# A decoder trunk with routed experts: the tokens of the next expert turned by VectorE, and expert weights laid over the partitions in quarters

## Chip, cores and metric

The kernel runs on one core of one Trainium2 chip. The metric is the device time of one execution in microseconds (us), as a median of several. The profiled execution is one of its own, and its trace gives the rows below.

## What is computed

The input is x, 256 tokens of 1024 features in float32. Two layers follow, and a last RMSNorm. Layer 0 is sliding-window attention (16 heads, window 128, sinks) and a dense SwiGLU of 2816. Layer 1 is stick-breaking attention and a SwiGLU of experts. Cut to the part that matters here:

```python
D_MODEL, SEQ, N_EXPERTS, TOP_K, EXPERT_DIM = 1024, 256, 8, 2, 3584

def swiglu(h, w_gate, w_up, w_down):
    return (jax.nn.silu(h @ w_gate) * (h @ w_up)) @ w_down

def moe_swiglu(h, router, w_gate, w_up, w_down):
    t = h.reshape(B * S, D)
    logits = (t @ router).astype(jnp.float32)
    top_vals, top_idx = lax.top_k(logits, TOP_K)
    gates = jax.nn.softmax(top_vals, axis=-1)
    combine = jnp.sum(jax.nn.one_hot(top_idx, N_EXPERTS) * gates[..., None], axis=1)
    out = jnp.zeros_like(t)
    for e in range(N_EXPERTS):
        out = out + combine[:, e:e + 1] * swiglu(t, w_gate[e], w_up[e], w_down[e])
    return out.reshape(B, S, D)
```

An expert is used by a part of the tokens only, and the kernel multiplies its weights with those alone.

## The kernel before

The span has two halves. The first 390 us or so are the two attentions and the dense SwiGLU, which the change leaves as they are. The rest is the expert loop: one *item* for each of the eight experts. An item takes up to 96 tokens (`CAP`, three chunks of `QUAD` = 32); if some expert had more tokens than that, further passes of eight items would follow, and with these inputs there are none: the trace has eight items.

**Weights.** An expert has 16 tiles of gate and up (8 of each, 128 of the 1024 rows of features by 3584 columns, 1792 KB) and four parts of down, each in two loads. They go through eight slots of SBUF, tile m into slot m mod 8 (`expert_loads`, L759). SP issues them in order; each waits until TensorE has done with the tile eight places earlier (`load_used`). The semaphore of a slot counts 16 for each DMA, and TensorE waits for the counts of `LANDED`. A tile of gate or up is one DMA over 128 partitions (L771). A part of down is a DMA of 1536 KB and one of 256 KB in each of its two slots.

**TensorE, one item** (`item`, L2309). First gate: for each tile t, 24 products of 448 columns, four at a time, each in its own group of 32 columns of the array, with weights `gathered[:, t, 32 tokens]`. Here `gathered` holds the item's tokens turned, feature on the partition: tile t holds features 128t to 128t + 127. Then `slot_sums("next")`, a small product that says which token is in which slot of the next item. Then up, like gate. Then down (`expert_down`, L2280), four parts j, each seven steps with three chunks and four products of 256 columns. After part 1 of down come eight transposes (`transposed_rows`, L2228): the rows of the next item's tokens, which have been gathered as rows, are turned into two banks of PSUM.

**The other engines, one item.** ScalarE applies silu to gate's six banks (L1150), then copies half of the turned rows from PSUM to `gathered` (L1145), then copies the down product (L1154, L1156). VectorE waits until the last scatter has landed, spreads the slots of the present item over the four groups of 32 partitions in 12 copies (L1630), works out the rows of the scatter (L1632 to L1637), makes the next placement matrix (`choose`, L1616), which TensorE needs for `slot_sums("next")`, copies its result (L1643, L1644), then multiplies gate by up and turns the product in blocks of 32x32, once for each of six banks (L1649, L1652), and copies the other half of the turned rows (L1624). GpSimd issues one indirect DMA that gathers 96 rows of 1024 features from `h_dram` into `h_rows` (L868), and after down three indirect DMAs that add the result, 128 rows of 256 features each, to `sum_dram` (L879).

**Before the loop** the first item's tokens aren't gathered by DMA but by TensorE, as a product of `h` with the placement matrix (`first_gather`, L2209), and copied by ScalarE and VectorE. The tail adds the last item's sums to x, applies the last norm and stores.

Engines are kept in order by semaphores alone. A bank of PSUM has one for full and one for free; the planner (`plan`, L193) only counts the uses of each bank.

Of the kernel before, what the change touches and what calls it, by code (L numbers as in the profile page):

```python
# [6 lines left out]
F32 = mybir.dt.float32  # L7
# [35 lines left out]
LOADS = 2 * DT + 2 * GROUPS  # L43
LANDED = (16, 32, 64)
PASSES = -(-SEQ // CAP)
# [147 lines left out]
def plan():  # L193
# [104 lines left out]
USES, FILLS, FREES = plan()  # L298
IN_LOOP = {"g", "u", "y", "next", "gather"}

# [29 lines left out]
def build(nc, a):  # L330

    ctx = ExitStack()
    with ctx:  # L333
# [52 lines left out]
        token = sb("token", [P, TB, 3])  # L386
        next_slots = sb("next_slots", [P, 3])
        slot_sum = sb("slot_sum", [P, CHUNKS, 3])
        slot_spare = sb("slot_spare", [P, CHUNKS])
        slot_row = [sb(f"slot_row{c}", [P, 1], I32) for c in range(CHUNKS)]  # L390
        slot_token = sb("slot_token", [P, CHUNKS])
        next_token = sb("next_token", [P, 1], I32)
        n_items = sb("n_items", [P, 1], I32)
# [92 lines left out]
        sum_dram = nc.dram_tensor("sum_dram", [(SEQ + CAP) * GROUPS, OUT], F32)  # L486

        def sum_rows(r0, r1):
            return sum_dram[r0 * GROUPS:r1 * GROUPS, :].rearrange("(r q) n -> r (q n)", q=GROUPS)

# [3 lines left out]
        scattered = sem("scattered")  # L494
        hidden_ready = sem("hidden_ready")
        x_added = sem("x_added")
        place_back_ready = sem("place_back_ready")
# [187 lines left out]
        def _(sp):  # L685
# [73 lines left out]
            def expert_loads(e, i):  # L759
                for m in range(LOADS):  # L760
                    if m >= SLOTS:
                        load_used(sp, m - SLOTS, 0 if i is None else i)
                    elif i is None:
                        slot_clear(m)
                    else:
                        load_used(sp, m - SLOTS + LOADS, i - 1)
                    slot, arrived = slots[m % SLOTS], load_full[m % SLOTS]
                    if m < 2 * DT:
                        kind, t = ("gate", "up")[m // DT], m % DT
                        src = a["moe_w_" + kind][0][bass.ds(e, 1), t * P:(t + 1) * P, :].rearrange("o d f -> (o d) f")  # L770
# [13 lines left out]
                    if part == 0:  # L784
                        sp.dma_start(slot[:, SLOT - HALF:SLOT], half).then_inc(arrived, 16)
# [28 lines left out]
        def _(pool):  # L814
# [40 lines left out]
            for tb in range(TB):  # L855
                pool.wait_ge(h_ready, (tb + 1) * DH)
                rows = slice(tb * P, (tb + 1) * P)
                pool.dma_start(h_dram[rows, :], h[:, tb, :]).then_inc(h_stored, 16)
                pool.dma_start(sum_rows(tb * P, (tb + 1) * P), x[:, tb, :]).then_inc(summed, 16)
# [33 lines left out]
        def _(act):  # L893
# [248 lines left out]

            def gathered_part(name, i=None):
                b = full(act, (name, 0), i)
                freed(nc.scalar.copy(gathered[:, 0:4, :], b[:, 0:4 * CAP].rearrange("p (t s) -> p t s", t=4)), (name, 0))  # L1145
# [11 lines left out]

            gathered_part("first gather")
            act.wait_ge(items_ready, 1)
# [17 lines left out]
        def _(dve):  # L1177
# [443 lines left out]

            def gathered_part(name, i=None):
                b = full(dve, (name, 1), i)
                freed(V.tensor_copy(gathered[:, 4:8, :], b[:, 0:4 * CAP].rearrange("p (t s) -> p t s", t=4)), (name, 1))  # L1624
# [61 lines left out]
            choose_weights(slice(0, 1))  # L1686
            gathered_part("first gather")
            b = full(dve, "first slots")
            steps.mark(V.tensor_copy(next_slots[0:CAP, :], b[0:CAP, 0:3]))
            steps.settle()  # L1690
            freed(V.tensor_copy(next_token[0:CAP, :], b[0:CAP, 0:1]), "first slots")
            dve.wait_ge(items_ready, 1)
# [38 lines left out]
        def _(pe):  # L1731
# [475 lines left out]


            def first_gather():  # L2209

                for q in range(2):
                    pe.wait_ge(h_ready, TB + 1 + q)
                    b = begin(pe, ("first gather", q))
                    for n in range(4):
                        for tb in range(TB):
                            t = 4 * q + n
                            ins = mm(b[:, n * CAP:(n + 1) * CAP], h[:, tb, t * P:(t + 1) * P], place[:, tb, :],
                                     tb == 0, tb == TB - 1)
                    filled(ins, ("first gather", q))

            def transposed_rows(i):

                pe.wait_ge(rows_gathered, i * 16 + 16)
                for q in range(2):
                    b = begin(pe, ("gather", q), i)
                    for n in range(4):
                        t = 4 * q + n
                        ins = nc.tensor.transpose(b[:, n * CAP:(n + 1) * CAP], h_rows[:, t * P:(t + 1) * P], ident[0:CAP, 0:CAP])  # L2228
                    filled(ins, ("gather", q))

            def quad(j):
                return slice(j * QUAD, (j + 1) * QUAD)

# [46 lines left out]
            def expert_down(i):  # L2280
                for j in range(GROUPS):
# [36 lines left out]
            def last_scattered(i):  # L2318
                pe.wait_ge(place_back_ready, 1)
                for q in range(2):  # L2320
                    taken(pe, ("gather", q), i)
                for tb in range(TB):
# [15 lines left out]
            for e in range(E - 1):  # L2338
                item(e)
            with pe.Fori(E - 1, items) as i:  # L2340
# [23 lines left out]
```

## Time and profile before

| | |
|---|---|
| median of 3 runs | 1289.89 us (1289.84 to 1290.16) |
| profiled execution | 1289.03 us |
| its span in the trace | 1287.3 us |
| TensorE busy with products | 1272.7 us (99%) |
| VectorE, ScalarE, GpSimd busy | 384.4, 246.8, 64.6 us |
| bytes moved by DMA | 429.29 MB |

The span runs from the first to the last instruction of the trace; the execution's own time is 1.7 us longer. PE is TensorE's products, PEld its loads of weights, DVE is VectorE, ACT ScalarE, POOL GpSimd, SPq the queue of SyncE, which issues the loads. A float32 product stands in the trace as two records. The ends of products are modelled from a pipeline, so that a busy TensorE needn't run at its peak.

### The profile page before, as it was taken

To read this page: it belongs to the slowest core of one execution; us is meant where nothing else is said; L and a number is where in the kernel's file an instruction comes from. 1 tells how busy PE (TensorE), PEld (TensorE's weight loads), DVE (VectorE), ACT (ScalarE), POOL (GpSimd) and SP (SyncE) were. 2 spreads that over 40 slices of the span, in tenths; PEclk is the share of its full clock that TensorE was granted. 3 is DMA by queue.
4 is the path that set the end of the run, shared out by engine and by line. 5 is a ranking of instruction groups with operands and counts; after the bars stand their busy time and mean duration, and the time that the engine had idled before them with its cause. 6 is when DMAs were issued, how large, how long until landed. Compare 5 with 4: busy or idle time off the path is not lost.

```text
span 1287.3 us, 30974 instructions
## 1 busy us (share of the span) xinstructions
PE 1272.7 (99%) x14108; PEld 744.9 (58%) x14108; DVE 384.4 (30%) x666; ACT 246.8 (19%) x367; POOL 64.6 (5%) x64
## 2 busy tenths in 40 slices
PE   9999999999999999999999999999999999999997
PEld 7888888888785455336435534633543453364354
DVE  6976766568753120111102012010201201110022
ACT  6774443454631100100010010001001001000102
POOL 3000000000100001000100100010010010001001
PEclk9999999999999999999999999999999999999999
DMA  9645653754259999999999999999999999999991
GB/s 319 222 147 197 206 182 122 231 192 163 74 204 396 411 412 427 411 392 421 409 404 413 412 414 397 421 412 402 413 410 407 408 421 410 401 417 406 403 382 47
DMA packets 105690, 429.29 MB, mean 333 GB/s; under 512 B 5990, under 2 KB 42576, under 8 KB 89184
## 3 DMA queue, kind: packets, MB, share of 16 engines
q1 hardware_dynamic: 100336, 417.70, 82.3%
q0 software_dynamic: 4816, 8.59, 2.6%
q8 instruction: 111, 1.82, 0.5%
q10 hardware_dynamic: 416, 1.09, 0.2%
q14 instruction: 11, 0.09, 0.0%
HBM read 421.05 MB, written 6.31 MB: 332 GB/s over the span
## 4 chain that ended last, share of the span: by engine, by line
PE 95%; issue 2%; DVE 2%; ACT 1%; POOL 0%; POOLq 0%; DVEq 0%
PE bank L1733 93%; PE bank L2228 1%; PE bank L1776 0%; PE bank L1973 0%; ACT work L1019 0%; ACT h L1019 0%; POOL split_area L853 0%; DVE split_area L643 0%; POOLq L333 0%; DVE work L1514 0%; PE bank L2182 0%; DVE split_area L1267 0%; DVE h L1368 0%; ACT work L1030 0%; ACT h L922 0%
## 5 line engine op out<-in xcount | busy, mean ns | idle before, releaser
L1733 PE MATMUL bank<-raw_area,late_area 128*32 128x448 f32 (+1 forms) x5760 | 438.6, 464 | 0.0
L1733 PE MATMUL bank<-late_area 128*32 128x448 f32 (+1 forms) x5760 | 438.4, 464 | 0.0
L1733 PEld LDWEIGHTS bank<-raw_area,late_area 128*32 128x32 f32 x5760 | 205.6, 110 | 223.3 <-issue 177.0
L1733 PE MATMUL bank<-split_area 128*128 128x512 f32 (+1 forms) x1848 | 331.0, 339 | 1.1 <-DVE split_area L1267 0.8
L1733 PEld LDWEIGHTS bank<-late_area 128*32 128x32 f32 x5760 | 194.3, 110 | 238.1 <-issue 180.9
L1733 PEld LDWEIGHTS bank<-split_area 128*128 128x128 f32 x1848 | 283.4, 189 | 42.5 <-issue 4.1
L643 DVE TENSOR_TENSOR split_area<-raw_area,split_area 128x2048 fp32r<-128x2048 f32 (+1 forms) x56 | 123.5, 2210 | 47.0 <-ACT split_area L621 47.0
L621 ACT CAST split_area<-raw_area 128x2048 fp32r<-128x2048 f32 (+1 forms) x59 | 107.7, 1833 | 72.2 <-PE bank L1733 70.0
L1630 DVE COPY slot_sum<-next_slots 32x3 f32<-32x3 f32 x96 | 15.3, 159 | 299.0 <-DMA sum_dram<-qT,slot_row 273.0
L1649 DVE SCALAR_TENSOR_TENSOR work<-bank,slot_sum,work 128x448 f32<-128x448 f32 x48 | 32.8, 684 | 233.0 <-PE bank L1733 229.3
L1145 ACT COPY late_area<-bank 128x384 f32<-128x384 f32 x9 | 4.3, 478 | 433.9 <-PE bank L2228 433.9
L1150 ACT ACTIVATE work<-bank 128x448 f32<-128x448 f32 x48 | 26.1, 543 | 265.6 <-PE bank L1733 265.6
L879 POOL DMA_INDIRECT sum_dram<-qT,slot_row x21 | 32.8, 1562 | 503.6 <-ACT qT L1154 499.3
L1624 DVE COPY late_area<-bank 128x384 f32<-128x384 f32 x9 | 5.0, 557 | 140.8 <-PE bank L2228 139.6
L1439 DVE TENSOR_REDUCE work<-bank 128x256 f32<-128x512 f32 x48 | 31.8, 684 | 1.3
L1652 DVE STREAM_TRANSPOSE late_area<-work 128x448 f32<-128x448 f32 x48 | 31.0, 645 | 1.7
L1154 ACT COPY qT<-bank 128x512 f32<-128x512 f32 x8 | 4.7, 585 | 134.8 <-PE bank L1733 134.8
L1643 DVE COPY next_slots<-bank 96x3 f32<-96x3 f32 x8 | 1.3, 157 | 84.6 <-PE bank L1733 84.6
L868 POOL DMA_INDIRECT kv_area<-h_dram,next_token x8 | 7.6, 950 | 262.5 <-DVE next_token L1644 262.5
L922 ACT ACTIVATE h<-x 128x512 f32<-128x512 f32 x20 | 12.6, 630 | 18.7 <-DVE x L1193 15.0
L853 POOL CAST split_area<-work 128x768 fp32r<-128x768 f32 x8 | 6.6, 826 | 170.4 <-DVE work L1519 170.4
L1733 PE MATMUL bank<-qT,kv_area 32*128 32x256 f32 (+2 forms) x112 | 10.3, 363 | 0.8 <-ACT work L1100 0.7
(207 smaller groups left out, 423.7 us busy)
## 6 DMA issues: line engine op xcount, KB each, us to landing
raw_area<-in_moe_w_gate SPq DMA_DIRECT2D x32, 1792.0 KB, 14.1
late_area<-in_moe_w_gate SPq DMA_DIRECT2D x32, 1792.0 KB, 13.2
raw_area<-in_moe_w_up SPq DMA_DIRECT2D x32, 1792.0 KB, 14.2
late_area<-in_moe_w_up SPq DMA_DIRECT2D x32, 1792.0 KB, 14.7
raw_area<-in_moe_w_down SPq DMA_DIRECT2D x32, 1536.0 KB, 12.6
late_area<-in_moe_w_down SPq DMA_DIRECT2D x32, 1536.0 KB, 12.0
raw_area<-in_sb_w_qkv SPq DMA_DIRECT2D x12, 1024.0 KB, 5.1
raw_area<-in_ffn_w_down SPq DMA_DIRECT2D x11, 1024.0 KB, 4.9
```

Source lines behind the costliest of these rows:

```text
L621: nc.scalar.copy(high[n % SPLIT][:, :, 0:c], raw[r][:, :, 0:c]).then_inc(high_done, 1)
L643: nc.vector.tensor_tensor(low[n % SPLIT][:, :, 0:c], raw[n % RAW][:, :, 0:c], high[n % SPLIT][:, :, 0:c].bitcast(F32), ALU.subtract).then_ ...
L868: pool.indirect_dma_start(out=h_rows, out_offset=None, in_=h_dram[:, :], in_offset=bass.IndirectOffsetOnAxis(next_token[0:CAP, 0:1], 0)).t ...
L879: pool.indirect_dma_start(out=sum_dram[:, :], out_offset=bass.IndirectOffsetOnAxis(slot_row[c][:, 0:1], 0), in_=y_sb[:, c, :], in_offset=N ...
L922: nc.scalar.activation(h[:, tb, cols], x[:, tb, cols], ACT.Square, accum_out=sumsq[:, tb, dh:dh + 1]).then_inc(sumsq_ready, 1)
L1150: freed(nc.scalar.activation(swiglu_part(b), p[:, 0:PART], ACT.Silu), ("g", b))
L1439: ins = V.tensor_reduce(out[:, s * SEQ:(s + 1) * SEQ], p.rearrange("p (a s) -> p s a", a=2), axis=AX.X, op=ALU.add)
L1630: ins = V.tensor_copy(slot_sum[j * QUAD:(j + 1) * QUAD, c, :], next_slots[c * QUAD:(c + 1) * QUAD, :])
L1649: freed(V.scalar_tensor_tensor(swiglu_part(b), p[:, 0:PART], weight, swiglu_part(b), ALU.mult, ALU.mult), ("u", b))
L1652: V.transpose(hidden_turned[:, b // 2, b % 2 * PART:(b % 2 + 1) * PART], swiglu_part(b)).then_inc(hidden_ready, 1)
L1733: return nc.tensor.matmul(out, lhsT, rhs, start=start, stop=stop, **kw)
L2228: ins = nc.tensor.transpose(b[:, n * CAP:(n + 1) * CAP], h_rows[:, t * P:(t + 1) * P], ident[0:CAP, 0:CAP])
```

## The change

It has three parts that depend on each other.

1. **Rows in quarters, turned by VectorE.** `h_dram` is seen as 1024 rows of 256 features, four for each token. GpSimd gathers the next item's rows with three indirect DMAs, one for each chunk of 32 tokens: partition 32q + s gets features 256q to 256q + 255 of slot s. The row numbers come from VectorE, which therefore spreads the next slots over the partitions at once (`slots_spread`: the 12 small copies) and no longer at the start of the item that uses them. Behind its six turned products VectorE turns each chunk in blocks of 32x32 straight into `gathered`. The transposes of TensorE and the two copies from PSUM go.
2. **Weights laid out alike.** A 32x32 transpose leaves each block in its own group of partitions, so tile t of `gathered` now holds features 256q + 32t to 256q + 32t + 31 in group q. The tiles of gate and up have to hold the same features. So each is loaded by four DMAs of 32 rows, one for each group of 32 partitions. Down is loaded as before.
3. **First gather in column groups.** The product that gathers the first item's tokens writes the same layout: 64 products with 32 columns of weights in place of 16 with 128, four groups of 32 columns, both halves begun with the first 128 tokens.

In place of the bank uses of "gather", TensorE waits for `gathered_ready`, and the last scatter for the banks of up.

```diff
-LANDED = (16, 32, 64)
+LANDED = (64, 128, 160)
...
-    u.use(("gather", 0), 1)
-    u.use(("gather", 1), 5)
...
-        h_rows = kv_area[0:CAP, 0:D]
+        h_rows = kv_area[:, 0:CHUNKS * OUT].rearrange("p (c n) -> p c n", c=CHUNKS)
...
-        h_dram = nc.dram_tensor("h_dram", [SEQ, D], F32)
+        h_dram = nc.dram_tensor("h_dram", [SEQ * GROUPS, OUT], F32)
...
-                        src = a["moe_w_" + kind][0][bass.ds(e, 1), t * P:(t + 1) * P, :].rearrange("o d f -> (o d) f")
-                        sp.dma_start(slot, src).then_inc(arrived, 16)
+                        w = a["moe_w_" + kind][0][bass.ds(e, 1), :, :].rearrange("o d f -> (o d) f")
+                        for q in range(GROUPS):
+                            r0 = q * OUT + t * QUAD
+                            sp.dma_start(slot[q * QUAD:(q + 1) * QUAD, :], w[r0:r0 + QUAD, :]).then_inc(arrived, 16)
...
             def rows_for_next(i):
-                taken(pool, "next", i)
-                pool.sem_inc(pool_steps, 1)
-                pool.indirect_dma_start(out=h_rows, out_offset=None, in_=h_dram[:, :],
-                                        in_offset=bass.IndirectOffsetOnAxis(next_token[0:CAP, 0:1], 0)).then_inc(rows_gathered, 16)
+                pool.wait_ge(next_rows_ready, i * CHUNKS + CHUNKS)
+                for c in range(CHUNKS):
+                    pool.sem_inc(pool_steps, 1)
+                    pool.indirect_dma_start(out=h_rows[:, c, :], out_offset=None, in_=h_dram[:, :],
+                                            in_offset=bass.IndirectOffsetOnAxis(next_row[c][:, 0:1], 0)).then_inc(rows_gathered, 16)
...
-                gathered_part("gather", i)
...
+            def slots_spread():
+                steps.settle()
+                for j in range(GROUPS):
+                    for c in range(CHUNKS):
+                        ins = V.tensor_copy(next_sum[j * QUAD:(j + 1) * QUAD, c, :], next_slots[c * QUAD:(c + 1) * QUAD, :])
+                link(ins)
...
             def item(i):
                 dve.wait_ge(summed, i * SUMS + SUM_STARTS)
-                for j in range(GROUPS):
-                    for c in range(CHUNKS):
-                        ins = V.tensor_copy(slot_sum[j * QUAD:(j + 1) * QUAD, c, :], next_slots[c * QUAD:(c + 1) * QUAD, :])
-                link(ins)
+                link(V.tensor_copy(slot_sum[:, :, :], next_sum[:, :, :]))
...
                 p = full(dve, "next", i)
-                steps.mark(V.tensor_copy(next_slots[0:CAP, :], p[0:CAP, 0:3]))
-                freed(V.tensor_copy(next_token[0:CAP, :], p[0:CAP, 0:1]), "next")
+                freed(V.tensor_copy(next_slots[0:CAP, :], p[0:CAP, 0:3]), "next")
+                taken(dve, "next", i)
+                slots_spread()
+                for c in range(CHUNKS):
+                    V.scalar_tensor_tensor(next_row[c][:, :], next_sum[:, c, 0:1], float(GROUPS), quarter[:, c:c + 1],
+                                           ALU.mult, ALU.add).then_inc(next_rows_ready, 1)
...
-                gathered_part("gather", i)
+                dve.wait_ge(rows_gathered, i * (16 * CHUNKS) + 16 * CHUNKS)
+                for c in range(CHUNKS):
+                    V.transpose(gathered[:, :, c * QUAD:(c + 1) * QUAD],
+                                h_rows[:, c, :].rearrange("p (t f) -> p t f", t=DT)).then_inc(gathered_ready, 1)
...
-                for q in range(2):
-                    pe.wait_ge(h_ready, TB + 1 + q)
-                    b = begin(pe, ("first gather", q))
-                    for n in range(4):
-                        for tb in range(TB):
-                            t = 4 * q + n
-                            ins = mm(b[:, n * CAP:(n + 1) * CAP], h[:, tb, t * P:(t + 1) * P], place[:, tb, :],
-                                     tb == 0, tb == TB - 1)
-                    filled(ins, ("first gather", q))
-
-            def transposed_rows(i):
-
-                pe.wait_ge(rows_gathered, i * 16 + 16)
-                for q in range(2):
-                    b = begin(pe, ("gather", q), i)
-                    for n in range(4):
-                        t = 4 * q + n
-                        ins = nc.tensor.transpose(b[:, n * CAP:(n + 1) * CAP], h_rows[:, t * P:(t + 1) * P], ident[0:CAP, 0:CAP])
-                    filled(ins, ("gather", q))
...
+                outs = [begin(pe, ("first gather", part)) for part in range(2)]
+                for tb in range(TB):
+                    pe.wait_ge(h_ready, DH * (tb + 1))
+                    for part in range(2):
+                        for n in range(HALF_T):
+                            for q in range(GROUPS):
+                                c0 = q * OUT + (part * HALF_T + n) * QUAD
+                                ins = mm(outs[part][quad(q), n * CAP:(n + 1) * CAP], h[:, tb, c0:c0 + QUAD], place[:, tb, :],
+                                         tb == 0 and n == 0, tb == TB - 1, skip_group_check=True)
+                        if tb == TB - 1:
+                            filled(ins, ("first gather", part))
...
-                    if j == 1:
-                        transposed_rows(i)
-
-            def item(i):
-                begin(pe, ("g", 1), i)
+
+            def item(i, first=False):
+                if first:
+                    taken(pe, ("first gather", 0))
+                else:
+                    pe.wait_ge(gathered_ready, i * CHUNKS)
```

## Rows read from the trace of the kernel before

**Rows 1.** The page: busy time, and GB/s in 40 slices of the span.

```profile
PE 1272.7 (99%) x14108; PEld 744.9 (58%) x14108; DVE 384.4 (30%) x666; ACT 246.8 (19%) x367; POOL 64.6 (5%) x64
...
GB/s 319 222 147 197 206 182 122 231 192 163 74 204 396 411 412 427 411 392 421 409 404 413 412 414 397 421 412 402 413 410 407 408 421 410 401 417 406 403 382 47
```

**Rows 2.** Chain that ended last, one item: start, us, what.

```profile
599.39 0.81 PE bank L2228 x8
600.20 108.68 PE bank L1733 x1448
```

**Rows 3.** Waits of SP's queue, 599.4 to 708.9 us: total, times, longest.

```profile
SPq L771 <- PE bank L1733: 63.3, 16, 5.6
```

**Rows 4.** Loads of up in three stretches: issue, start, and time to landing.

```profile
L771 SPq DMA_DIRECT2D raw_area<-in_moe_w_up x4: 333/333/333, 513.6 to 527.1; - x4
...
DMA to landing us min/median/max: 11.9/12.1/12.3
...
L771 SPq DMA_DIRECT2D raw_area<-in_moe_w_up x1: 333/333/333, 1061.0 to 1061.0; - x1
...
DMA to landing us min/median/max: 15.6/15.6/15.6
...
L771 SPq DMA_DIRECT2D late_area<-in_moe_w_up x1: 333/333/333, 1079.0 to 1079.0; - x1
...
DMA to landing us min/median/max: 14.7/14.7/14.7
```

**Rows 5.** The last loads of down (1239 to 1240 us), and TensorE's last products with them.

```profile
L782 SPq DMA_DIRECT2D late_area<-in_moe_w_down x1: 383/383/383, 1239.3 to 1239.3; - x1
...
DMA to landing us min/median/max: 10.6/13.5/16.4
...
1269.81 5.58 PE L1733 MATMUL bank<-late_area 128*32 128x256 f32 x100
```

**Rows 6.** Timeline of TensorE: router, first gather, first slots; a load of weights in gate.

```profile
389.23 1.44 PE L1733 MATMUL bank<-qT,early_area 128*32 128x256 f32 x16
...
395.31 3.77 PE L1733 MATMUL bank<-work,h 128*128 128x96 f32 x32
399.00 0.30 PE L1733 MATMUL bank<-token,work 128*32 128x3 f32 x12
...
655.22 0.15 PEld L1733 LDWEIGHTS bank<-raw_area,late_area 128*32 128x32 f32 x4 [0.23 <-issue]
```

**Rows 7.** One item: timeline of VectorE, TensorE, GpSimd; the landing of its scatters.

```profile
639.86 2.06 DVE L1630 COPY slot_sum<-next_slots 32x3 f32<-32x3 f32 x12 [39.07 <-DMA sum_dram<-qT,slot_row]
...
643.22 0.45 DVE L1616 TENSOR_SCALAR work<-consts,pcol 128x96 f32<-128x96 f32 x2
...
654.37 0.25 PE L1733 MATMUL bank<-token,work 128*32 128x3 f32 x9
...
691.63 0.65 DVE L1652 STREAM_TRANSPOSE late_area<-work 128x448 f32<-128x448 f32 x1
...
620.48 1.56 POOL L879 DMA_INDIRECT sum_dram<-qT,slot_row  x1 [0.30 <-issue]
...
sum_dram<-qT,slot_row POOLq DMA_INDIRECT x3, 14.3
```

**Rows 8.** Timeline of SP's queue: loads before the first item, two issues of down.

```profile
356.10 19.81 SPq L771 DMA_DIRECT2D raw_area<-in_moe_w_gate  x3
382.14 6.73 SPq L771 DMA_DIRECT2D late_area<-in_moe_w_gate  x4
...
659.25 0.38 SPq L782 DMA_DIRECT2D raw_area<-in_moe_w_down  x1
659.83 0.34 SPq L785 DMA_DIRECT2D raw_area<-in_moe_w_down  x1
```

**Rows 9.** DMA issues of the page: KB each, us to landing.

```profile
qT<-in_onehot ACTq DMA_DIRECT2D x1, 32.0 KB, 4.9
```

**Rows 10.** DMA queues, 599.4 to 708.9 us: packets, MB, share of 16 engines.

```profile
q1 hardware_dynamic: 6654, 44.01, 97.6%
```

More of the change, by code:

```diff
@@ L298 @@
 USES, FILLS, FREES = plan()
-IN_LOOP = {"g", "u", "y", "next", "gather"}
+IN_LOOP = {"g", "u", "y", "next"}
 def looped(key):
@@ L387, in build @@
         next_slots = sb("next_slots", [P, 3])
+        next_sum = sb("next_sum", [P, CHUNKS, 3])
         slot_sum = sb("slot_sum", [P, CHUNKS, 3])
+        quarter = sb("quarter", [P, CHUNKS])
         slot_spare = sb("slot_spare", [P, CHUNKS])
@@ L391, in build @@
         slot_token = sb("slot_token", [P, CHUNKS])
-        next_token = sb("next_token", [P, 1], I32)
+        next_row = [sb(f"next_row{c}", [P, 1], I32) for c in range(CHUNKS)]
         n_items = sb("n_items", [P, 1], I32)
@@ L483, in build, with whole_rows @@
         bias_dram = nc.dram_tensor("bias_dram", [H, 2 * WINDOW], F32)
-        h_dram = nc.dram_tensor("h_dram", [SEQ, D], F32)
+        h_dram = nc.dram_tensor("h_dram", [SEQ * GROUPS, OUT], F32)
         sum_dram = nc.dram_tensor("sum_dram", [(SEQ + CAP) * GROUPS, OUT], F32)
+        def whole_rows(dram, r0, r1):
+            return dram[r0 * GROUPS:r1 * GROUPS, :].rearrange("(r q) n -> r (q n)", q=GROUPS)
         def sum_rows(r0, r1):
-            return sum_dram[r0 * GROUPS:r1 * GROUPS, :].rearrange("(r q) n -> r (q n)", q=GROUPS)
+            return whole_rows(sum_dram, r0, r1)
         load_full = [sem(f"load_full{n}") for n in range(SLOTS)]
@@ L495, in build @@
         hidden_ready = sem("hidden_ready")
+        next_rows_ready = sem("next_rows_ready")
+        gathered_ready = sem("gathered_ready")
         x_added = sem("x_added")
@@ L856, in _ @@
                 pool.wait_ge(h_ready, (tb + 1) * DH)
-                rows = slice(tb * P, (tb + 1) * P)
-                pool.dma_start(h_dram[rows, :], h[:, tb, :]).then_inc(h_stored, 16)
+                pool.dma_start(whole_rows(h_dram, tb * P, (tb + 1) * P), h[:, tb, :]).then_inc(h_stored, 16)
                 pool.dma_start(sum_rows(tb * P, (tb + 1) * P), x[:, tb, :]).then_inc(summed, 16)
@@ L1140, in _ @@
             nc.scalar.preload_act_table(ACT.Silu)
-            def gathered_part(name, i=None):
-                b = full(act, (name, 0), i)
-                freed(nc.scalar.copy(gathered[:, 0:4, :], b[:, 0:4 * CAP].rearrange("p (t s) -> p t s", t=4)), (name, 0))
             def item(i):
@@ L1156, in item @@
                 freed(nc.scalar.copy(y_sb[:, 2, :], p[:, 0:OUT]), ("y", 1))
-            gathered_part("first gather")
+            b = full(act, ("first gather", 0))
+            freed(nc.scalar.copy(gathered[:, 0:4, :], b[:, 0:4 * CAP].rearrange("p (t s) -> p t s", t=4)), ("first gather", 0))
             act.wait_ge(items_ready, 1)
@@ L1620, in choose_weights @@
                 V.tensor_copy(token[:, :, 1:2], comb[:, :, e]).then_inc(weights_ready, 1)
-            def gathered_part(name, i=None):
-                b = full(dve, (name, 1), i)
-                freed(V.tensor_copy(gathered[:, 4:8, :], b[:, 0:4 * CAP].rearrange("p (t s) -> p t s", t=4)), (name, 1))
+            def slots_spread():
[4 more added lines that the diff above has]
+                link(ins)
             def item(i):
                 dve.wait_ge(summed, i * SUMS + SUM_STARTS)
-                for j in range(GROUPS):
-                    for c in range(CHUNKS):
-                        ins = V.tensor_copy(slot_sum[j * QUAD:(j + 1) * QUAD, c, :], next_slots[c * QUAD:(c + 1) * QUAD, :])
-                link(ins)
+                link(V.tensor_copy(slot_sum[:, :, :], next_sum[:, :, :]))
                 link(V.tensor_tensor(slot_spare[:, :], slot_sum[:, :, 2], minus_slot_rows, ALU.mult))
@@ L1686, in _ @@
             choose_weights(slice(0, 1))
-            gathered_part("first gather")
+            b = full(dve, ("first gather", 1))
+            freed(V.tensor_copy(gathered[:, 4:8, :], b[:, 0:4 * CAP].rearrange("p (t s) -> p t s", t=4)), ("first gather", 1))
             b = full(dve, "first slots")
-            steps.mark(V.tensor_copy(next_slots[0:CAP, :], b[0:CAP, 0:3]))
-            steps.settle()
-            freed(V.tensor_copy(next_token[0:CAP, :], b[0:CAP, 0:1]), "first slots")
+            freed(V.tensor_copy(next_slots[0:CAP, :], b[0:CAP, 0:3]), "first slots")
+            taken(dve, "first slots")
+            slots_spread()
+            link(V.tensor_tensor(quarter[:, :], slot_rows, minus_slot_rows, ALU.add))
             dve.wait_ge(items_ready, 1)
@@ L2206, in _, with first_gather @@
             filled(mm(b[:, 2 * E:3 * E], ones[:, :], chosen[:, 0:E], False, True, skip_group_check=True), "places")
-            def first_gather():
-                for q in range(2):
-                    pe.wait_ge(h_ready, TB + 1 + q)
-                    b = begin(pe, ("first gather", q))
-                    for n in range(4):
-                        for tb in range(TB):
-                            t = 4 * q + n
-                            ins = mm(b[:, n * CAP:(n + 1) * CAP], h[:, tb, t * P:(t + 1) * P], place[:, tb, :],
-                                     tb == 0, tb == TB - 1)
-                    filled(ins, ("first gather", q))
-            def transposed_rows(i):
-                pe.wait_ge(rows_gathered, i * 16 + 16)
-                for q in range(2):
-                    b = begin(pe, ("gather", q), i)
-                    for n in range(4):
-                        t = 4 * q + n
-                        ins = nc.tensor.transpose(b[:, n * CAP:(n + 1) * CAP], h_rows[:, t * P:(t + 1) * P], ident[0:CAP, 0:CAP])
-                    filled(ins, ("gather", q))
             def quad(j):
                 return slice(j * QUAD, (j + 1) * QUAD)
+            def first_gather():
+                outs = [begin(pe, ("first gather", part)) for part in range(2)]
[9 more added lines that the diff above has]
+                            filled(ins, ("first gather", part))
             def slot_sums(key, i=None):
@@ L2319, in last_scattered @@
                 pe.wait_ge(place_back_ready, 1)
-                for q in range(2):
-                    taken(pe, ("gather", q), i)
+                for b in range(2 * CHUNKS):
+                    taken(pe, ("u", b), i)
                 for tb in range(TB):
@@ L2338, in _ @@
             for e in range(E - 1):
-                item(e)
+                item(e, e == 0)
             with pe.Fori(E - 1, items) as i:
```

## The prediction

> **What bounds the kernel now.** I read the page first [rows 1]: TensorE is busy 99% of the span, but from the thirteenth slice of the span on DMA moves 382 to 427 GB/s as well, far above its rate before. Two engines look full, and the page's shares don't say which one sets the end, so I read the chain that ended last [rows 2]. In the expert loop it is only TensorE: 108.68 us of products, then 0.81 us at L2228, and again, an item of 109.49 us. The waits of SP [rows 3] agree: in one such stretch its loads of gate and up alone wait 63.3 us for TensorE to free a slot, and the chain shows no wait of TensorE for a load. So today TensorE is the limit.
>
> But how close is DMA? The landings tell it [rows 4]. The loads of up issued from 513.6 us on land 11.9 to 12.3 us after issue (median 12.1); the first of the same loads five items later, 15.6 us. Issues keep TensorE's pace of 109.49 us, so landings fall behind by 3.5 / 5 = 0.7 us an item: DMA needs 110.2 us and is already the slower of the two. It is hidden because the eight slots were loaded ahead. At the end, the last load lands by 1239.3 + 16.4 = 1255.7 us [rows 5]. TensorE finishes at 1269.81 + 5.58 = 1275.4 and needs that load for its last nine groups of products, 3.9 us, so at 1271.5. **The whole cover that DMA has left is 15.8 us over 8 items**, 2 us an item. That number decides this change.
>
> **TensorE's part.** Removed: 8 times the 0.81 us of transposes, all on the chain, 6.5 us. The first gather grows from 32 records of 128x128 weights (3.77 us, [rows 6]) to 128 records of 128x32. Below, it costs as the slot sums, 12 in 0.30 us: 3.2 us. Above, as the router's quads, 16 in 1.44 us, but with 256 columns for 96: 11.5 us. Weights of that shape load four in 0.15 us (the row of weight loads), which gives 32 x 0.15 = 4.7 us; I take this, since 96 columns are few: +0.9 us, bounds -0.6 and +7.7. It starts when it did, as the placement matrix comes last. ScalarE's copy of the first half is hidden by the remaining quarter of the gather and the slot sums. Sum: -6.5 + 0.9 = **-5.6 us**.
>
> **VectorE, GpSimd, ScalarE.** Moved: the 12 small copies (2.06 us, [rows 7]) leave the start of the item, where they follow the scatter, and run behind the copy of the next slots. The chain to the next placement gets 1.9 us shorter; it ended at 643.22 + 0.45 = 643.7 where TensorE asked at 654.4, so nothing is gained either. Behind the slots (about 655) now come 12 copies, three small operations of 0.16 us, then three gathers instead of one on GpSimd's queue. These have the shape of the scatters, 1.56 us each with 0.30 between: 657.6 + 5.6 = 663, and 14.3 us to land: 677. VectorE comes to them behind its last transpose at 692.3, so they are covered by 15 us. Queued behind these waits on VectorE are only its three transposes (448 columns take 0.65 us, so at most 2 us); behind the gathers on GpSimd, the scatters, which wait for the down product anyway. The tile stands at about 694.3. TensorE wants it at the next item's start, which is eight tiles of 4.5 us ahead of its next slots at 654.4 + 109.5: 728, so some 33 us later. ScalarE loses a copy that nobody waited for. All this at nothing; it would have a price only past those 15 and 33 us.
>
> **The loads.** A tile of gate or up was one DMA of 128 rows of 14 KB; it becomes four of 32 rows, 80 DMAs an item for 32, the same bytes. SP's price: about 0.33 us each and 0.58 us start to start [rows 8], 2.3 us a tile of TensorE's 4.5. Over 16 tiles that is 16 x (2.3 - 0.6) = 27 us more an item, covered by the 63.3 us that SP now waits; without that cover SP would be the limit only past 4.5 us a tile.
>
> The price that matters is the rate. Now, a full tile landed at 1061.0 + 15.6 = 1076.6 and the fourth after it at 1079.0 + 14.7 = 1093.7 [rows 4]: 4.28 us a tile, 429 GB/s, all 128 partitions written at once by the 16 queues. Afterwards each queue has two rows of each DMA, and all sixteen write the same 32 partitions, then the next 32. Call f the factor on 4.28 us. Below, f = 1: the queues are the limit and don't care where they write. Above, f = 4: what limits is the intake of the partitions. The trace has no large transfer into 32 partitions; the one DMA of that height is 32 KB in 4.9 us [rows 9], which is latency and shows no rate. An item has 16 such tiles, all eight 128 x 4.28 = 548 us, so
>
> end of span = 1255.7 + 15.8 + 548 (f - 1), where that is above 1281.7.
>
> The gain is whole up to f = 1.019 and gone at 1.029. With no row between the ends I take their middle on a scale of ratios, 2, and less a little because the queues won't stay in step (gathers and scatters fall on them unevenly) and those that have moved on to other partitions don't hinder the rest: f = 1.8, an estimate. That gives 1271.5 + 438 = 1710, less up to 18 us, since the stream now stands idle between its first three loads at 356 us and the fifth slot at 382 [rows 8], and a slower one wouldn't; I take 14: 1696. The profiled execution took 1289.0 for its span of 1287.3, and the median of the runs is 0.9 above that: 1696 + 2.6 = 1699, so **1700 us**.
>
> The Trainium skill speaks against the change at this place ("SBUF — State Buffer", section "Door 1: The DMA port swizzle"): 32 partitions reach 8 of 16 ports, and 1 MiB into them went at 189 GB/s where 128 partitions took 328. "DMA: Bandwidth & Descriptors", "Rules for kernel authors", adds that transfers to disjoint partitions serialize and one over 128 partitions is to be used. By ports alone f would be 2, the end near 1805 to 1820; no run here shows it. By a rule that only bytes count, the sum would be 1284.
>
> **The rivals.**
> - *Queues are the limit (faster).* f stays under 1.019, and the end is 1287.3 - 5.6 = 1281.7, as a median 1284. For it: SP's queue holds the DMA engines for 97.6% of an item's time [rows 10], so they look like the limit themselves, and rows of 14 KB stay whole. Against: it must hold within 2%, and no row shows it. It decides up to f = 1.019. Chance 0.29.
> - *Completions.* An item's 6654 packets on SP's queue are 2048 rows, 4096 rows of down and 16 for each of 32 DMAs (6656); 48 more DMAs bring 768. Below, they cost nothing. Above, each costs as the mean packet, 0.976 x 109.5 x 16 / 6654 = 0.257 us, 48 on each queue, 12.3 us an item: 1271.5 + 98 = 1370. As most of a mean packet is bytes, a few us an item are likelier: 1290 to 1320. With milder forms of the contention up to f = 1.25 (1411), chance 0.13. That the cost just eats the gain: 0.05, at 1287 to 1292.
> - *Contention of queues that write the same few partitions, f of 1.25 to 2.1.* My forecast, 1410 to 1820. Own range 1500 to 1815. Chance 0.48.
> - *Worse than that*, toward f = 4 (2915): 0.05.
> - The split isn't undone by the program: each DMA is its own instruction, so that it does nothing has no chance of note.
>
> **The numbers.** This kernel's runs agree within 0.03%; 0.2% is 2.6 us. Faster 0.29, same 0.05, slower 0.13 + 0.48 + 0.05 = 0.66. The likeliest case gives 1700. The range reaches from the free case with the gather at its lowest, 1282, to f = 2 with its idle start used, 1815.
>
> **What would show it.** L2228 is gone from the chain whatever happens. If I am right, TensorE's chain breaks up into waits for loads of gate and up, above all from the first item on; GB/s in these stretches falls to 220 to 260 while down keeps near 400; SP's waits for TensorE shrink; the granted clock may fall in the gaps. If the free case holds, the item lasts 108.7 us and landings creep by 0.7 to 1.5 us an item, at most up to the end of the last one. With the completions rival, GB/s falls by some per cent, evenly. I am wrong if a tile of four DMAs still lands every 4.3 us.

## The result and the profile after

The changed kernel takes **1781.59 us** (median of 6 runs, 1757.61 to 1816.43) against 1289.87 us (6 runs beside it): a ratio of 1.374, 95% interval 1.370 to 1.378. It is slower by 37%. The forecast was 1700 us, the range 1282 to 1815; that range reaches from a faster kernel to one 41% slower, so the time alone confirms little. Runs of the kernels whose loads come too late scatter by 3 to 5%, and each ratio here leaves the disturbed ones out. The profiled execution took 1806.8 us for a span of 1805.1, so 1.4% above the median.

The page of the changed kernel: busy time, the clock granted to TensorE in tenths and GB/s by slices of 45 us, and who is on the chain that ended last, by engine and by line.

```profile
PE 1406.6 (78%) x14140; PEld 743.6 (41%) x14140; DVE 392.6 (22%) x718; ACT 243.4 (13%) x359; POOL 81.3 (5%) x80
...
PEclk9999999989899889998998898889987988898889
...
GB/s 337 129 198 190 141 232 187 74 200 257 218 365 235 228 258 323 243 246 325 264 230 222 315 239 225 217 271 263 236 230 286 255 231 223 285 249 230 221 274 161
...
PE 51%; DMA 22%; another core or an unknown queue 13%; SPq 8%; issue 3%; DVE 2%; ACT 1%; POOL 0%; POOLq 0%; DVEq 0%
PE bank L1744 50%; DMA raw_area<-in_moe_w_gate 11%; DMA late_area<-in_moe_w_gate 8%; SPq L791 3%; SPq L777 3%; DMA late_area<-in_moe_w_up 3%; SPq L788 2%; DMA work<-bias_dram 0%; SPq L786 0%; DMA bias_dram<-work 0%; PE bank L1787 0%; DVE split_area L647 0%; DVE work L1370 0%; DVE peak L1380 0%
```

Against [rows 1], the 382 to 427 GB/s of the loop have become a comb: about 215 to 270 for most of an item, higher for a slice or so where loads of down run. Only half of the chain is TensorE, where [rows 2] had TensorE alone; the rest is loads on their way (22%), a queue that the profile does not name (13%) and the queue of SyncE (8%). The waits of TensorE itself (line, what for, total us, times, longest), none of which it had for a load before:

```profile
PE bank L1744 <- DMA late_area<-in_moe_w_up: 128.4, 24, 12.3
PE bank L1744 <- DMA raw_area<-in_moe_w_up: 85.1, 30, 5.4
PE bank L1744 <- DMA late_area<-in_moe_w_gate: 74.6, 28, 5.1
PE bank L1744 <- DMA raw_area<-in_moe_w_gate: 61.1, 22, 4.8
```

The timeline of TensorE in one gate (start, us, products, then in brackets the idle time before them and what ended it) gives the rate:

```profile
1072.93 4.72 PE L1744 MATMUL bank<-raw_area,late_area 128*32 128x448 f32 x48 [1.07 <-issue]
1081.22 7.36 PE L1744 MATMUL bank<-raw_area,late_area 128*32 128x448 f32 x48 [3.58 <-DMA raw_area<-in_moe_w_gate]
1089.69 4.72 PE L1744 MATMUL bank<-raw_area,late_area 128*32 128x448 f32 x48 [1.11 <-DMA raw_area<-in_moe_w_gate]
...
1115.01 7.53 PE L1744 MATMUL bank<-late_area 128*32 128x448 f32 x48 [3.75 <-DMA late_area<-in_moe_w_gate]
```

Each row is one tile. From 1072.93 to 1115.01 lie five tiles, 8.42 us each, where a tile landed every 4.28 us before [rows 4]: **f = 1.97**, or 1.835 MB / 8.42 us = 218 GB/s. The clock falls too: behind gaps of some 3.6 us a tile's products take 7.4 us instead of 4.72. In gate that costs nothing of its own, since the products still end before the next tile is there. At the end of up it does: the last two tiles, which are used together, take 11.26 us in this item where two take 9.4 at the full clock, and down starts right behind them. In down, with its loads over 128 partitions, the slice of 1220 to 1230 us moves 396 GB/s (us, then busy times and counts of PE, PEld, DVE, ACT, POOL, granted clock, DMA share, GB/s):

```profile
1220.00:1230.00 10.00, 10.00 (x192) 6.19 (x187) 0.00 (x0) 0.00 (x0) 0.00 (x0) 1.00 1.03 396
```

The other steps. First the timeline of TensorE from the first gather to the first gate, in the changed kernel and, from the line with 3.26 on, in e6 (below), which has the same gather:

```profile
397.05 4.50 PE L1744 MATMUL bank<-work,h 128*32 128x96 f32 x128
402.73 0.29 PE L1744 MATMUL bank<-token,work 128*32 128x3 f32 x10 [1.15 <-issue]
...
396.98 3.26 PE L1744 MATMUL bank<-work,h 128*32 128x96 f32 x128
402.73 0.29 PE L1744 MATMUL bank<-token,work 128*32 128x3 f32 x10 [2.47 <-issue]
```

Then VectorE and GpSimd of one item, and the landing of its gathers:

```profile
1139.88 2.06 DVE L1628 COPY next_sum<-next_slots 32x3 f32<-32x3 f32 x12
1141.97 0.30 DVE L1649 SCALAR_TENSOR_TENSOR next_row<-next_sum,quarter 128x1 int32<-128x1 f32 x3
...
1143.11 1.02 POOL L874 DMA_INDIRECT kv_area<-h_dram,next_row  x1 [65.72 <-DVE next_row L1649]
...
DMA to landing us min/median/max: 10.7/12.2/13.5
```

The first gather took 4.50 us (forecast 4.7, before 3.77 in [rows 6]), but that is not its price: from 397 to 400 us the granted clock was 0.50. In e6, with the clock back at 1.00 from 398 us on, the same products took 3.26 us, less than the old ones. What was not forecast are gaps: TensorE stands idle within the first slot sums and behind them, 1.15 and 0.72 us here, 2.47 and 0.73 in e6, where [rows 6] has none. Both kernels go on at the same 402.73 us, and the profile names nobody that they wait for; the cause stays open. The gathers are issued 1.0 us apiece, not 1.56, and land 12 us later; nobody waits for them. L2228 is gone. But for these gaps of 2 to 3 us, the new work is where the prediction had it, and the 490 us are the loads: 349 us of waits in the rows above, and 134 us of products that take longer at the lower clock.

### The profile page after: what moved, and what is told of

Its sections match the earlier page's. It is cut to its first block, busy times and chain, and to the rows that moved or that the text cites. A ratio compares the mean times of both kernels' runs of the same rounds, so it can differ in the third digit from the quotient of the medians.

```text
span 1805.1 us, 31989 instructions
## 1 busy us (share of the span) xinstructions
PE 1406.6 (78%) x14140; PEld 743.6 (41%) x14140; DVE 392.6 (22%) x718; ACT 243.4 (13%) x359; POOL 81.3 (5%) x80
## 4 chain that ended last, share of the span: by engine, by line
PE 51%; DMA 22%; another core or an unknown queue 13%; SPq 8%; issue 3%; DVE 2%; ACT 1%; POOL 0%; POOLq 0%; DVEq 0%
PE bank L1744 50%; DMA raw_area<-in_moe_w_gate 11%; DMA late_area<-in_moe_w_gate 8%; SPq L791 3%; SPq L777 3%; DMA late_area<-in_moe_w_up 3%; SPq L788 2%; DMA work<-bias_dram 0%; SPq L786 0%; DMA bias_dram<-work 0%; PE bank L1787 0%; DVE split_area L647 0%; DVE work L1370 0%; DVE peak L1380 0%
## 5 line engine op out<-in xcount | busy, mean ns | idle before, releaser
L1744 PE MATMUL bank<-late_area 128*32 128x448 f32 (+1 forms) x5760 | 512.9, 514 | 229.9 <-DMA late_area<-in_moe_w_up 128.4
L1744 PE MATMUL bank<-raw_area,late_area 128*32 128x448 f32 (+1 forms) x5760 | 498.1, 504 | 151.5 <-DMA raw_area<-in_moe_w_up 85.1
L1744 PEld LDWEIGHTS bank<-late_area 128*32 128x32 f32 x5760 | 201.5, 119 | 539.5 <-issue 316.2
L1744 PEld LDWEIGHTS bank<-raw_area,late_area 128*32 128x32 f32 x5760 | 200.9, 116 | 440.6 <-issue 207.1
L874 POOL DMA_INDIRECT kv_area<-h_dram,next_row x24 | 23.7, 986 | 486.2 <-DVE next_row L1649 481.4
L1628 DVE COPY next_sum<-next_slots 32x3 f32<-32x3 f32 x108 | 17.2, 159 | 1.7
L928 ACT ACTIVATE h<-x 128x512 f32<-128x512 f32 x20 | 12.6, 630 | 18.5 <-DVE x L1195 15.0
```

The source lines that it names most:

```text
L874: pool.indirect_dma_start(out=h_rows[:, c, :], out_offset=None, in_=h_dram[:, :], in_offset=bass.IndirectOffsetOnAxis(next_row[c][:, 0:1], ...
L1744: return nc.tensor.matmul(out, lhsT, rhs, start=start, stop=stop, **kw)
```

## The experiments

**e1: the split alone.** Everything of the kernel before, but for the load:

```diff
-                        sp.dma_start(slot, src).then_inc(arrived, 16)
+                        for q in range(GROUPS):
+                            rows = slice(q * QUAD, (q + 1) * QUAD)
+                            sp.dma_start(slot[rows, :], src[rows, :]).then_inc(arrived, 16)
```

(`LANDED` becomes (64, 128, 160), here and in e2, e3, e8, e9.)

> The kernel before, with nothing changed but the load of a tile of gate and up: four DMAs of 32 rows each (partitions 0 to 31, 32 to 63, 64 to 95, 96 to 127), the same rows in the same places. Theory P (all queues write the same 32 partitions at once, and those take half the rate): the whole loss comes back without the rest of the change, f = 1.97, 8.4 us a tile, 1780 us within 25. Theory C (cost of each DMA, 48 more an item): the same. Rival R (the loss comes from the new gather, the waits for it or the source rows that lie 256 apart): 1290 us within 5.

Measured: 1790.8 us median (1746.1 to 1810.4, 4 runs), no interval for the ratio. The lowest run lies 456 us above the kernel before, the lowest of the changed kernel 468. Its waits for tiles are those of the changed kernel (timeline of TensorE):

```profile
1084.96 4.72 PE L1735 MATMUL bank<-raw_area,late_area 128*32 128x448 f32 x48 [1.82 <-DMA raw_area<-in_moe_w_gate]
1093.18 6.41 PE L1735 MATMUL bank<-raw_area,late_area 128*32 128x448 f32 x48 [3.50 <-DMA raw_area<-in_moe_w_gate]
1101.46 4.72 PE L1735 MATMUL bank<-raw_area,late_area 128*32 128x448 f32 x48 [1.86 <-DMA raw_area<-in_moe_w_gate]
```

8.25 us a tile here, 8.03 over the eight tiles of this gate (8.41 in the changed kernel). The split alone brings nearly the whole loss, with source rows that are neighbours; R is out.

**e2: as many DMAs, other partitions.**

```diff
-                            rows = slice(q * QUAD, (q + 1) * QUAD)
+                            rows = slice(q, P, GROUPS)
```

> As e1, but each of the four DMAs takes every fourth row, into every fourth partition (0, 4, ... 124; then 1, 5, ... 125, and so on). Number, size, rows and completions of the DMAs are those of e1, and so are the bytes; only which partitions one DMA names is different. Theory P: the 16 queues write all over the 128 partitions at any time, so f falls to 1.0 to 1.05 and the time to 1290 to 1300 us. Theory C, and its variant that two rows for each queue are too few: no change against e1, 1780 us.

Measured: 1290.23 us (10 runs), ratio 0.9999, interval 0.999 to 1.0008. The whole loss is gone; TensorE waits for no load in the loop. One item of it moves as before (windows: us, busy times and counts of PE, PEld, DVE, ACT, POOL, then granted clock, DMA share, GB/s):

```profile
600.00:709.50 109.50, 109.50 (x1465) 50.48 (x1461) 12.21 (x38) 4.70 (x9) 5.61 (x4) 1.00 1.02 410
```

So neither the number of DMAs, nor their completions (768 more an item), nor two rows for each queue cost anything that can be measured. What costs is which 32 rows one DMA takes: this is the experiment that decides the case against the price of a DMA. It does not part two things, since with the partitions it changes the source rows of a DMA as well (every fourth of a tile, not 32 neighbours). No run has the one without the other, so that the reading of neighbouring rows in HBM costs is not excluded. Against it: the kernel before reads 128 neighbouring rows in one DMA at 429 GB/s, and e1 and the changed kernel, whose four groups of rows lie side by side in the one and 256 rows apart in the other, are slow alike.

**e3: four DMAs over all partitions, shorter packets.**

```diff
-                            rows = slice(q * QUAD, (q + 1) * QUAD)
-                            sp.dma_start(slot[rows, :], src[rows, :]).then_inc(arrived, 16)
+                            cols = slice(q * SPAN, (q + 1) * SPAN)
+                            sp.dma_start(slot[:, cols], src[:, cols]).then_inc(arrived, 16)
```

> As e1, but each of the four DMAs takes all 128 rows and 896 of the 3584 columns. As many DMAs as in e1, each over all partitions; packets of 3.5 KB instead of 14 KB, four times as many. Theory P: no contention; the shorter packets may cost some per cent, 1290 to 1340 us. Theory C: 1780 us.

Measured: 1297.48 us (4 runs), ratio 1.0051, 1.0036 to 1.0067. The chain (start, us, what) shows when the loss comes:

```profile
932.20 108.68 PE bank L1735 x1448
1041.69 59.03 PE bank L1735 x773
1100.71 3.35 SPq L773
...
1110.40 13.84 DMA late_area<-in_moe_w_up
```

For five whole items TensorE runs at 108.68 us as in [rows 2] (the last of them stands here); in the next, at 1100 us, the cover is used up and the chain goes through loads and SP's issues. A rate that is only a little lower costs nothing for 700 us and then is seen. 3.5 of the 9 us in this profile are a later start of the loop (gate begins at 402.82 us, before at 399.29), not the loads.

**e4 and e7: the rest of the change without the split.** The layouts can be made to fit on the other side: GpSimd reorders the columns of h once in SBUF, and tile loads and first gather stay as before.

```diff
-                pool.dma_start(whole_rows(h_dram, tb * P, (tb + 1) * P), h[:, tb, :]).then_inc(h_stored, 16)
+                nc.gpsimd.tensor_copy(h_turned[:, tb, :].rearrange("p (q t f) -> p q t f", q=GROUPS, t=DT),
+                                      h[:, tb, :].rearrange("p (t q f) -> p q t f", q=GROUPS, t=DT)).then_inc(h_reordered, 1)
+                pool.wait_ge(h_reordered, tb + 1)
+                pool.dma_start(whole_rows(h_dram, tb * P, (tb + 1) * P), h_turned[:, tb, :]).then_inc(h_stored, 16)
```

> The changed kernel with its new gather and VectorE's transposes, but with one DMA of 128 rows for a tile again, and the first gather of the kernel before. To make the layouts fit, GpSimd reorders the columns of h in SBUF once, ahead of the store to HBM, so that quarter q of a row holds the features of partition group q in all eight tiles. The output is the reference's. If the step on TensorE's part of the prediction is right, 8 times 0.81 us go and nothing else changes: 1283.4 us within 1. Rival: the transposes were hidden or their time comes back as a wait for loads, since the DMA queues had 15.8 us of cover left and now fall behind by 1.5 us an item: 1287 to 1292 us.

Measured: 1286.7 us (7 runs), ratio 0.9971, 0.996 to 0.9982; a gain, but half of what was expected. In its chain a conversion in the router (128x16 numbers) that takes 0.17 us in the kernel before shows

```profile
393.19 1.00 DVE route L1599
```

while GpSimd's copy ran. That is 0.8 us; the loop of this profile starts 2.7 us later (402.03 us for 399.29), as the granted clock was also down, 0.72 from 394 to 400 us where the kernel before has 1.00. e7 issues the stores of x first and lets the copies wait for `weights_ready`:

> As e4, with GpSimd's two reordering copies moved behind the router's work (they wait for the first weights), where nothing of VectorE is on the path. In e4 one small operation of VectorE in the router took 1.0 us instead of 0.18 beside the copy, and the loop began 1.1 us later. If that was the missing part: 1.1 us less than e4, so 1285.5 by e4's median, and 4.5 to 6 us below the kernel before. Rival: the copies didn't matter and the rest went to loads that land later: as e4, 1286.7 us.

Measured: **1283.16 us** (5 runs), ratio 0.9953, 0.994 to 0.9967: 6.35 us below the 1289.51 beside it, more than the 4.5 to 6 that were expected, and better than the rival. Its reordering is now off the path (timeline of GpSimd), and the slots of item 0 and of item 7 (TensorE) give the period of an item:

```profile
398.48 1.04 POOL L867 COPY kv_area<-h 128x1024 f32<-128x1024 f32 x1 [0.77 <-DVE token L1627]
```

```profile
435.81 0.27 PE L1749 MATMUL bank<-token,work 128*32 128x3 f32 x10
...
1195.63 0.27 PE L1749 MATMUL bank<-token,work 128*32 128x3 f32 x10
```

(1195.63 - 435.81) / 7 = 108.55 us for 109.49: a turn of the transposes was worth 0.94 us, not 0.81. The loads of up landed after 12.6 us (median) in the second item and then

```profile
DMA to landing us min/median/max: 21.2/21.5/22.0
```

in the eighth: 1.5 us later each item, as the prediction had it for a TensorE that gets faster. The cover held.

**e5: 64 rows at a time.**

```diff
-                        sp.dma_start(slot, src).then_inc(arrived, 16)
+                        for q in range(2):
+                            rows = slice(q * P // 2, (q + 1) * P // 2)
+                            sp.dma_start(slot[rows, :], src[rows, :]).then_inc(arrived, 16)
```

> The kernel before with a tile of gate and up loaded by two DMAs of 64 rows, partitions 0 to 63 and 64 to 127: four rows for each queue, 16 DMAs more an item. Theory P1 (a partition, or a small group, takes only so much, and 32 of them take 218 GB/s): 64 take twice that, so f is 1.0 and the time 1290 us within 5. Theory P2 (entries into SBUF that serve 0 to 31 and 32 to 63 alike, and others for 64 to 127, as the Trainium skill has it in 'SBUF — State Buffer', 'Door 1: The DMA port swizzle'): a DMA of 64 rows reaches the same half of the entries as one of 32, so f stays near 1.9 and the time is 1700 to 1800 us.

Measured: 1760.9 us (4 runs), ratio 1.3605, 1.3536 to 1.3674. Two tiles of its gate:

```profile
1083.12 6.41 PE L1735 MATMUL bank<-raw_area,late_area 128*32 128x448 f32 x48 [3.44 <-DMA raw_area<-in_moe_w_gate]
1091.40 4.72 PE L1735 MATMUL bank<-raw_area,late_area 128*32 128x448 f32 x48 [1.87 <-DMA raw_area<-in_moe_w_gate]
```

8.28 us: twice the partitions and no better than e1. P1 is out. It is the behaviour that the section "Door 1: The DMA port swizzle" of the Trainium skill's "SBUF — State Buffer" gives for partitions 0 to 31 and 0 to 63, the same 8 of 16 ports; its limit for 8 ports, about 218 GB/s, is what the five tiles of the changed kernel show, and the gate of e1, with 8.03 us a tile or 228 GB/s, lies somewhat above it.

**e6: the groups in another order.**

```diff
-                        for q in range(GROUPS):
+                        for q in (0, 2, 1, 3):
```

> The changed kernel with the four DMAs of a tile issued for the partition groups 0, 2, 1, 3 instead of 0, 1, 2, 3. Theory P2 (two halves of the entries): each DMA now goes to the other half than the one before, so two queues that share an entry are out of each other's way once they are one DMA apart instead of two; if queues drift apart at all, f falls, to 1.2 to 1.8, 1400 to 1720 us. If queues that share an entry stay in step, nothing changes: 1780 us within 25. Theory P1: nothing changes.

Measured: 1651.5 us (4 runs), ratio 1.2675, 1.2615 to 1.2735, where the order 0, 1, 2, 3 gave 1.374. The order of four DMAs alone is worth some 130 us. Its tiles come in two speeds:

```profile
1045.05 4.72 PE L1744 MATMUL bank<-late_area 128*32 128x448 f32 x48 [0.49 <-DMA late_area<-in_moe_w_gate]
1050.22 4.72 PE L1744 MATMUL bank<-late_area 128*32 128x448 f32 x48 [0.45 <-DMA late_area<-in_moe_w_gate]
...
1066.31 4.72 PE L1744 MATMUL bank<-raw_area,late_area 128*32 128x448 f32 x48 [0.32 <-issue]
1074.50 6.00 PE L1744 MATMUL bank<-raw_area,late_area 128*32 128x448 f32 x48 [3.47 <-DMA raw_area<-in_moe_w_up]
```

5.2 us for one, 8.2 for another. This fits queues that meet at an entry and at other times are out of each other's way; it was not seen queue by queue, so it stays an argument. The order of the source rows changed with it.

**e8 and e9: how large is the cover?** e2, with the contiguous groups in a few tiles alone.

```diff
-                            rows = slice(q, P, GROUPS)
+                            rows = slice(q * QUAD, (q + 1) * QUAD) if i is None and m >= DT else slice(q, P, GROUPS)
```

> The kernel e2 (four DMAs of every fourth row, which cost nothing), but the eight tiles of up of the first expert alone are loaded by four DMAs of 32 neighbouring rows. These take 8.4 us instead of 4.3 each, 33 us in all. If the cover is what the prediction says, 15.8 us at the end of the loop, and DMA never catches up since it is the slower one anyway, 33.2 - 15.8 = 17.4 us come out at the end: 1307 us within 3. Rival: loads catch up in the following seven items (their queues have room): 1290 to 1295 us. Rival: no cover, all of it is seen: 1323 us.

Measured: 1312.33 us (4 runs), ratio 1.0166, 1.0147 to 1.0185: 22.6 us more, 5 beyond the expected 17.4, between cover and no cover, nearest to the first. Nothing is caught up. The first item's transposes (L2230) in its chain, and TensorE at the last two tiles of up, which it uses together:

```profile
511.05 0.81 PE bank L2230 x8
...
480.84 12.08 PE L1735 MATMUL bank<-late_area 128*32 128x448 f32 x96 [9.43 <-DMA late_area<-in_moe_w_up]
```

The kernel before has these transposes at 489.90, so 21.15 us of the 23.8 by which this profile is longer come out in the first item. They are of three kinds. The loop began 1.9 us later (gate at 401.16 us for 399.29), with the clock at 0.57 from 394 to 398 us. The two tiles took 12.08 us, 2.6 more than at the full clock. The other 16.4 to 16.7 are the wait for the loads. So 16 to 17 of the 33 us were hidden in the first item: about the 15.8 us of the prediction, and the miss against 17.4 is in the main the start and the clock. The rest comes in items 5 to 7, which take 110.1 to 110.5 us, the pace that the prediction had reckoned for the loads (110.2).

> As e8 with the last two tiles of up alone: 8.3 us more of DMA time, which is less than the cover of 15.8 us. By the prediction's cover nothing is seen: 1290 us within 2. Rival, no cover: 1298 us.

(`m >= 2 * DT - 2` in the same line.) Measured: 1291.94 us (11 runs), ratio 1.0012, 1.0003 to 1.0021: within the 2 us around 1290 that were expected, and 2.2 us above the kernel before. The profile is 2.0 us longer, and 1.5 of them are there before the first slow load is used. The product with `ones` in the router and the first gate, in the kernel before and, from the second pair on, in e9; then e9's first transposes:

```profile
394.37 1.10 PE L1733 MATMUL bank<-ones 128*128 128x512 f32 x2
399.29 18.25 PE L1733 MATMUL bank<-raw_area,late_area 128*32 128x448 f32 x192
...
394.35 2.06 PE L1735 MATMUL bank<-ones 128*128 128x512 f32 x2
400.83 18.25 PE L1735 MATMUL bank<-raw_area,late_area 128*32 128x448 f32 x192
...
491.45 0.81 PE bank L2230 x8
```

The gate begins 1.54 us later and the transposes come 1.55 us later (489.90 before), so item 0 lost nothing to the loads: the 8.3 us are hidden there whole. In the whole loop TensorE waits once for a load, 0.3 us, in the seventh item.

## Why the prediction came out as it did

- **TensorE the limit, DMA just behind it with 15.8 us of cover.** Right as an argument: the landings fell behind as reckoned (e7), and e3 shows the cover running out after 700 us. In size it holds too, as far as the profiles show: 16 to 17 us in the first item (e8), and a delay of 8.3 us is hidden there (e9).
- **TensorE's part, -6.5 + 0.9 us.** The transposes were worth 0.94 us an item, 7.5 in all. The gather was mis-sized: its products took 3.26 us in e6, near the lower bound of 3.2, not 4.7. What its step left out are the gaps behind it: from the start of the gather to the first gate it is 6.7 us in the changed kernel and 6.8 in e6, for 4.0 before. e7, which keeps the old gather, gains 6.35 us. That the gain is real was right; it was just never to be seen beside the split.
- **VectorE, GpSimd, ScalarE at nothing.** Right for the loop: in the loop no wait of TensorE names them in the profile after.
- **The rate of the split loads.** That a DMA into a block of partitions runs slower, whatever their number and completions, was right (e1, e2), with the reservation made at e2 on the source rows. That it is a matter of few partitions was not: 64 are as slow as 32 (e5). So the upper bound f = 4, the intake of the partitions, had no ground, and that the middle between 1 and 4 lies near the truth is luck. Mis-sized was the term f = 1.8; it is 1.97 in the profile. With it the prediction's own sum gives 1255.7 + 15.8 + 548 x 0.97 = 1803, less up to 18 us: 1785 to 1803, where the span of this profile is 1805 and the median time 1782. The count of ports that the prediction put beside its sum, from the section "Door 1: The DMA port swizzle" of the Trainium skill's "SBUF — State Buffer", gives f = 2, and the 1.97 of the trace agrees. The step that failed is "less a little because the queues won't stay in step": with the order 0, 1, 2, 3 that bought next to nothing. It buys much with 0, 2, 1, 3 (e6).
- **The bounds.** Two do not follow from the sum. f = 2.1 gives 1271.5 + 603 + 2.6 = 1877, less up to 18, not 1820; and f = 2 with the idle start used gives 1804, not 1815. The measured 1781.6 lies within them either way.
- **The rivals.** That queues don't care where they write is refuted (e1). Completions cost nothing (e2), so the 0.257 us put on each as an upper bound was no guide. f up to 4 is refuted by e5 as well as by f itself: the intake isn't that of single partitions. The advice that the prediction cites last, from "Rules for kernel authors" in the Trainium skill's "DMA: Bandwidth & Descriptors", speaks of two halves of the partitions; carried over to any disjoint partitions it does not hold, as the four DMAs of e2 run at the full rate.
- **What would show it.** GB/s of 220 to 260 in gate and up, the broken chain, the clock in the gaps: as told. Down reaches 396, but not all the time: from 1190 to 1210 us, about the end of up, the DMA engines are busy 0.74 of the time.

## What to carry to other kernels

A DMA is not only bytes and packets. In a stream that has to run at the full rate, a DMA over all 128 partitions or over every fourth kept it here, and one over a block of 32 or 64 took up to half of it away. Where a layout asks for blocks, change the side that is written once (here h, 2 us of GpSimd off the path) rather than the side that is streamed. And reckon how many us the loads are ahead and by how much they fall behind an item: that tells in advance whether a slower load costs nothing, or all. Before a difference of 2 us in a profile is put down to a change, look where it arises: in e2, e3, e8 and e9 the loop had begun 1.5 to 3.6 us later.

## What had not been expected of the hardware

- Every fourth row in one DMA runs at the full rate: 32 partitions, 2 rows for each queue, 410 GB/s over an item (e2).
- Four times the packets (3.5 KB for 14 KB) cost 0.5% of the kernel, no more (e3).
- The order of four DMAs to disjoint partitions changed the time from 1.374 to 1.268 of the kernel before (e6).
- A conversion on VectorE of 0.17 us took 1.00 us beside a copy of GpSimd (e4). Moving the copies behind the router brought the median from 1286.7 to 1283.2.
- In the router the granted clock fell to 0.50 in some executions and stayed at 1.00 in others, behind the same wait of 0.84 us. In the profile of e2 it was 0.50 from 395 to 401 us, and the first gate began at 402.91 us for 399.29; these 3.6 us are all by which its span is longer.
